# A two-layer transformer block on one core: the 512-column matrix passes take their columns sixteen by sixteen from the two halves in turn

### What is the reference?

```python
# layer 1
z    = rmsnorm(x) @ w_in                       # 2048 -> 3392
q    = rmsnorm(z[..., c1:c2]) @ w_uq           # 768 -> 1536
kv   = rmsnorm(z[..., c2:c3]) @ w_ukv          # 512 -> 2048
mix  = concat([rmsnorm(conv_u), rmsnorm(causal_attention(...))]) @ w_out   # 2048 -> 2048
x    = x + rmsnorm(mix)
hf   = rmsnorm(x)
x    = x + rmsnorm((silu(hf @ w_gate) * (hf @ w_up)) @ w_down)             # 2048 -> 5632 -> 2048
# layer 2
proj = rms_norm(x) @ w_in_2                    # 2048 -> 4640
x    = x + concat([window_attention(...), bidirectional_gla(...)]) @ w_out_2
x    = x + conv_gated_ffn(rms_norm(x), w_up_2, conv_w_2, conv_b_2, w_down_2)   # 2048 -> 11264, 5632 -> 2048
```

### Which lines change?

A helper `woven` turns a 512-column row into the order 0 to 15, 256 to 271, 16 to 31, 272 to 287 and so on: 32 runs of 16 columns, taken from the two halves in turn. It is applied to the output in `ps` and to both weight operands alike, so each sum lands at the same address as before. Rows of other widths stay in a row, and so do the passes of another function, `gemm_by_half`.

```diff
+            def woven(row):
+
+                return row.rearrange("p (h n e) -> p n h e", h=2, e=16) if row.shape[1] == NB else row
+
             def gemm_tile(c0, step, A, k0, banks, start, stop, second=None):
...
-                        wh, wl = w_hi[:, s, k, :width], w_lo[:, s, k, :width]
+                        o, wh, wl = woven(o), woven(w_hi[:, s, k, :width]), woven(w_lo[:, s, k, :width])
                         pe.matmul(o, xh, wh, start=first, stop=False)
                         pe.matmul(o, xh, wl, start=False, stop=False)
                         mm = pe.matmul(o, xl, wh, start=False, stop=last)
...
             def three(o, x, w, start, stop):
 
-                pe.matmul(o, x[0], w[0], start=start, stop=False)
-                pe.matmul(o, x[0], w[1], start=False, stop=False)
-                return pe.matmul(o, x[1], w[0], start=False, stop=stop)
+                o, wh, wl = woven(o), woven(w[0]), woven(w[1])
+                pe.matmul(o, x[0], wh, start=start, stop=False)
+                pe.matmul(o, x[0], wl, start=False, stop=False)
+                return pe.matmul(o, x[1], wh, start=False, stop=stop)
```

### What did one profiled run look like?

The page is one execution under the profiler, slowest core; times in us unless marked ns, Lnnn a source line. Parts: engine busy times, 40 slices in busy tenths (PEclk is TensorE's granted clock), DMA queues, the critical chain, the costliest instruction groups (busy, mean ns, idle before and its releaser), DMA issues.

```text
span 2138.7 us, 27894 instructions
## 1 busy us (share of the span) xinstructions
PE 2123.2 (99%) x9739; PEld 1762.8 (82%) x9739; DVE 1701.1 (80%) x2489; ACT 1166.1 (55%) x1521; POOL 49.8 (2%) x59
## 2 busy tenths in 40 slices
PE   9999999999999999999999999999999999999999
PEld 7897888888888888888889878888888888888887
DVE  5899977888888867864555557569999999999877
ACT  6556665444544444544466436555666666655454
POOL 1000000000000000000000033000000000000000
PEclk9999999999999999999999999999999999999999
DMA  7665355666666666566555644456666666656655
GB/s 225 198 176 170 120 181 151 213 188 186 201 202 191 191 197 214 189 215 194 157 164 166 173 125 148 147 178 187 188 195 191 190 193 189 196 178 197 214 198 177
DMA packets 216080, 393.31 MB, mean 184 GB/s; under 512 B 13519, under 2 KB 58137, under 8 KB 215739
## 3 DMA queue, kind: packets, MB, share of 16 engines
q1 hardware_dynamic: 215819, 391.13, 59.5%
q10 hardware_dynamic: 176, 1.06, 0.1%
HBM read 390.04 MB, written 2.10 MB: 183 GB/s over the span
## 4 chain that ended last, share of the span: by engine, by line
PE 84%; DVE 9%; issue 4%; ACT 2%; DVEq 0%; ACTq 0%; POOL 0%; POOLq 0%
PE ps L625 22%; PE ps L627 22%; PE ps L626 22%; PE ps L938 4%; PE ps L940 4%; PE ps L939 4%; DVE w_lo L2014 2%; DVE val_T L2067 2%; DVE gate_T L2067 1%; PE ps L663 1%; ACT w_hi L1343 1%; DVE cv L2126 0%; DVE stage L2861 0%; DVE stage L2869 0%; PE ps L1123 0%
## 5 line engine op out<-in xcount | busy, mean ns | idle before, releaser
L2014 DVE TENSOR_TENSOR w_lo<-raw,w_hi 128x1024 fp32r<-128x1024 f32 (+2 forms) x724 | 864.2, 1205 | 300.4 <-ACT w_hi L1343 293.4
L1343 ACT ACTIVATE w_hi<-raw 128x1024 fp32r<-128x1024 f32 (+2 forms) x724 | 748.4, 1041 | 598.6 <-PE ps L627 469.5
L625 PE MATMUL ps<-w_hi,hT_hi 128*128 128x512 f32 (+2 forms) x1904 | 744.2, 391 | 3.5 <-DVE w_lo L2014 2.8
L627 PE MATMUL ps<-w_hi,hT_lo 128*128 128x512 f32 (+2 forms) x1904 | 734.7, 386 | 0.0
L626 PE MATMUL ps<-w_lo,hT_hi 128*128 128x512 f32 (+2 forms) x1904 | 734.4, 386 | 0.0
L625 PEld LDWEIGHTS ps<-w_hi,hT_hi 128*128 128x128 f32 x1904 | 358.1, 188 | 78.2 <-DVE w_lo L2014 6.5
L627 PEld LDWEIGHTS ps<-w_hi,hT_lo 128*128 128x128 f32 x1904 | 357.9, 188 | 67.8
L626 PEld LDWEIGHTS ps<-w_lo,hT_hi 128*128 128x128 f32 x1904 | 358.3, 188 | 64.3
L625 PE MATMUL ps<-w_hi,aT_hi 128*128 128x512 f32 x544 | 212.0, 390 | 1.0 <-DVE w_lo L2014 1.0
L626 PE MATMUL ps<-w_lo,aT_hi 128*128 128x512 f32 x544 | 211.7, 389 | 0.0
L627 PE MATMUL ps<-w_hi,aT_lo 128*128 128x512 f32 x544 | 211.6, 389 | 0.0
(11 more groups left out here) (393 smaller groups left out, 1914.5 us busy)
## 6 DMA issues: line engine op xcount, KB each, us to landing
raw<-in_w_up SPq DMA_DIRECT2D x264, 512.0 KB, 3.9
raw<-in_w_down SPq DMA_DIRECT2D x172, 512.0 KB, 4.6
raw<-in_w_gate SPq DMA_DIRECT2D x88, 512.0 KB, 4.3
raw<-in_w_in SPq DMA_DIRECT2D x80, 464.0 KB, 3.5
raw<-in_w_out SPq DMA_DIRECT2D x64, 512.0 KB, 3.9
raw<-in_w_in SPq DMA_DIRECT2D x64, 256.0 KB, 3.3
raw<-in_w_in SPq DMA_DIRECT2D x24, 448.0 KB, 3.6
raw<-in_w_uq SPq DMA_DIRECT2D x9, 512.0 KB, 3.9
```

Source lines behind the costliest of these rows:

```text
L625: pe.matmul(o, xh, wh, start=first, stop=False)
L627: mm = pe.matmul(o, xl, wh, start=False, stop=last)
L1343: act.activation(w_hi[:, s, :kc, :width], raw[:, s, :kc, :width], ACT.Copy).then_inc(hi_ready, 1)
L2014: dve.tensor_tensor(w_lo[:, s, :kc, :width], raw[:, s, :kc, :width], w_hi[:, s, :kc, :width].bitcast(F32), ALU.subtract).then_inc(lo_ready, 1)
```

### How fast was the old version?

| what | value |
|---|---|
| time, median of 2 runs | 2137.6 us (2136.22 to 2138.98) |
| span of the profiled execution (its own time) | 2138.7 us |
| granted TensorE clock over the span | 0.998 |
| TensorE weight loads busy | 1762.8 us (82%) |
| VectorE busy | 1701.1 us (80%) |
| ScalarE busy | 1166.1 us (55%) |
| VectorE in 40 slices, tenths | 5899977888888867864555557569999999999877 |
| chain that ended last | PE 84%, DVE 9%, issue 4%, ACT 2% |

### Did it help?

New time over old: 1.0413, so slower.

With the woven order the kernel takes 2226.68 us (median of 2 runs, 2226.5 to 2226.87) against 2137.6 us before: a ratio of 1.0413, 95% interval 1.0393 to 1.0433. It is 89.1 us slower, outside the range of 2050 to 2150 us.

The account below looks back on a forecast made before the run. The prediction took TensorE, busy 99% of the span, to bound the kernel: 6816 passes times a change of about 0 ns left about 2137 us. It predicted 2136 us, with a range of 2050 to 2150 us.

Parts of the forecast that it names:

- That TensorE bounds the kernel, and that only the distance of its passes can move the time: Whole kernel: TensorE busy 99% of the span; the change adds or removes no pass, load, wait or byte.
- Each woven run is still sixteen neighbours, 64 bytes, on both sides, so I expect the reading and writing rate to hold: Woven 512-column passes: reading weight columns and writing sums keep their rate, a change of about 0 ns a pass.
- The forecast's sum: Shown groups of TensorE passes: 6816 passes times a change of about 0 ns, so about 2137 us.
- the 32 cycles a pass carries beyond its columns: 512-column TensorE passes: 13.3 ns extra each, probably a fixed price of changing the loaded operand, untouched by column order.
- The rival on the slower side: Woven passes: each of 32 jumps costs a cycle in reading or adding, 13.3 ns a pass, 91 us; slower chance 0.22.

### Why was the prediction wrong?

The main cause: TensorE reads the streamed weight columns more slowly when they come in runs of 16 neighbours. A 512-column pass of this kernel then takes 240.0 ns in place of 226.7 to 227.7 ns, and 7545 such passes stand one behind the other on an engine that is busy 99% of the span. With the reading alone woven the kernel took 2225.71 us, practically the 2226.68 us of the change; with the writing alone woven 2139.71 us, beside 2138.46 us for the kernel before. How busy VectorE is plays no visible part: in the changed kernel the woven passes start 240.0 ns apart both from 1040 to 1090 us, where VectorE was busy for 22.71 of 50 us, and from 1900 to 1940 us, where it was busy for 35.85 of 40 us.

- **That TensorE bounds the kernel, and that only the distance of its passes can move the time: right.** The change in that distance accounts for the result: over the 40 us from 700 us on it grew from 227.7 to 240.0 ns, and 12.3 ns times 7545 passes is 92.8 us, against 89.1 us measured; summed over all woven passes, the distances grew by 89.7 us. The other engines' busy times stayed (VectorE 1701.1 and 1704.1 us). Their longer waits are a consequence: ScalarE's wait for a freed weight buffer, `w_hi` behind the last pass of a tile, grew from 469.5 to 577.7 us.
- **"Each woven run is still sixteen neighbours, 64 bytes, on both sides, so I expect the reading and writing rate to hold": this step failed**, in its half on reading. The forecast's sum took from it a change of about 0 ns a pass; it measured 12.3 ns. That sixteen neighbours are enough had no row behind it; the kernel before has no woven pass to read it from. The runs set the limit: in runs of 64 columns the kernel took 2138.9 us (ratio 0.9999, interval 0.9990 to 1.0009), in runs of 32 columns 2202.73 us, of 16 columns 2226.68 us, of 8 columns 2252.56 us. The half on writing held.
- **That the 32 cycles a pass carries beyond its columns are a price that weaving can't take away: borne out, as far as tried.** Weaving gave none of them back in any pattern: the shortest distances, 227.6 ns with the writing alone woven and 227.8 ns with runs of 64, are those of passes in a row (227.7 ns). What the 32 cycles are was not tried, and that the price is fixed is not shown: in the kernel before, most 464-column passes start anywhere from 205 to 215 ns apart, 12 to 22 ns beyond their columns.
- **The rival on the slower side, a cycle for each of the 32 jumps, 2228 us: right in the time, wrong in the law.** If a jump cost a cycle, 16 jumps would cost 6.7 ns and 64 jumps 26.7 ns on top of the 227 ns of a pass in a row; runs of 32 columns measured 236.6 ns and runs of 8 columns 243.3 ns, some 9 and 16 ns more. That 32 jumps and 32 cycles met was a coincidence, and luck helped the time: the rival took 13.3 ns for 6816 passes, where 12.3 ns and 7545 passes were measured, and the two misses nearly cancel. Its place was open between reading and adding; it is reading. With 0.22 it had the smallest chance of the three, and the range left it out.
- **The halves play no part.** With the same runs of 16 but jumps of 32 columns that do not alternate between the halves, the kernel took 2226.69 us, beside 2226.68 us.

The Trainium skill, page "Advanced Engine Details and Errata", section "Memory Cachelines", says that the on-chip memory SBUF, where the weight buffers lie, gives full performance as long as further accesses hit the same line of 16 bytes, at least two to a line. By that rule runs of 16 float32 columns, which fill whole lines, should cost nothing; the runs here differ from it, at 240.0 ns a pass, and the measurement decides. The same section says of the bank that any non-contiguous pattern slows matrix passes significantly, and that every two consecutive elements should be contiguous for best throughput. With the writing alone woven, in runs of 16 contiguous elements, a pass took 227.6 ns: that differs from the first sentence and agrees with the second, though runs of two were not tried.

What stays open: why the price sets in between 64 and 32 columns and then grows by only 3.3 to 3.4 ns for each doubling of the runs. No run separates the length of a run from the number of runs in a pass, or a fetch unit of some size from a price that part of the pass hides. Every pass here has a weight load of its own beside it, and whether that load takes part was not tried; nor was whether other data types share the limit.

### What carries over to other kernels?

Where TensorE streams without gaps, the price of an access pattern is read from the distance of the starts of its passes, and reading and writing are tried apart: here, in runs of 16 columns, the first cost 4% and the second nothing. In passes like these, keep the streamed operand (32-bit elements, `fp32r` in the profile) in runs of 64 columns or more; if a layout must be interleaved, let the sums in the bank carry the jumps. And when a forecast rests on "the rate will hold" for a pattern that no row of the profile contains, that step deserves a wider range than the sum does.

### What did the runs show of the hardware?

At a granted clock of 1.0 (2.4 GHz), a 512-column pass (streamed operand `fp32r`) with a weight load of its own took 227.7 ns in a row, 227.8 ns in runs of 64 columns, 236.6 ns in runs of 32, 240.0 ns in runs of 16 and 243.3 ns in runs of 8, each over the 40 us from 700 us on in its run. So even runs of 8, with 64 of them in a pass, cost only 7% of a pass. The jump's distance, 32 or 256 columns, made no difference (240.0 ns both), and writing the sums in runs of 16 none either (227.6 ns).
